# A sixth load slot, lent by two buffers that are free for a while

## The diff under test

Two more slots are defined, `key_slot` in the place of the fourth natural x tile (`xn` tile 3) and `value_slot` at 128 KB of the overlay area, where u's rounded own columns lay and the gate rows `g1row` come later. They are never in use together. A block may go to the first if it is issued after the last key weights are used and if its work is done before that x tile is fetched in the plan; to the second if it is issued after the last weights of the query and gate groups and its work is done before the first gate row is written. Such a block then takes the slot that was used longest ago out of six, and no longer `n % RING`. By the plan, blocks 65 to 91 have the first extra slot to choose from and blocks 100 to 134 the second, out of 161 ahead of the feed-forward part. ScalarE gets two waits: before it issues x tile 3, and before it writes the first gate row, for VectorE to have finished with the last block in the slot. The data, the order of the loads and every arithmetic instruction stay as they were.

```diff
--- before.py
+++ after.py
@@ -310,14 +310,38 @@
 FFN_BLOCK = BLOCK_AT["w", FIRST_HALF["ua", 0] // 2]
 
 
+KEY_SLOT, VALUE_SLOT = RING + MORE, RING + MORE + 1
+X_SLOT_TILE = 3
+
+
+def worked_off(n):
+
+    what, i = RING_BLOCKS[n]
+    return PLAN.index(("prep", 2 * i + 1) if what == "w" else ("ada", i))
+
+
+def extra_slot(n):
+
+    if BLOCK_AT["w", LAST_HALF["ka", AH - 1] // 2] + RING < n and worked_off(n) < PLAN.index(("x_nat", X_SLOT_TILE)):
+        return KEY_SLOT
+    if BLOCK_AT["w", LAST_HALF["q", 4] // 2] + RING < n and worked_off(n) < PLAN.index(("grow_e", 0)):
+        return VALUE_SLOT
+    return None
+
+
 def ring_slots():
 
-    late = [(FFN_BLOCK + i) % RING for i in range(RING)] + list(range(RING, RING + MORE))
-    slots, before, count, last, seen = [], [], [], {}, {}
+    slots, before, count, last, seen = [], [], [], {s: s - RING for s in range(RING)}, {}
     for n in range(len(RING_BLOCKS)):
-        s = n % RING if n < FFN_BLOCK else late[(n - FFN_BLOCK) % (RING + MORE)]
+        if n < FFN_BLOCK:
+            extra = extra_slot(n)
+            s = min([*range(RING)] + [extra] * (extra is not None), key=lambda s: last.get(s, -RING))
+        else:
+            if n == FFN_BLOCK:
+                late = sorted(range(RING), key=last.get) + list(range(RING, RING + MORE))
+            s = late[(n - FFN_BLOCK) % (RING + MORE)]
         slots.append(s)
-        before.append(last.get(s))
+        before.append(last[s] if last.get(s, -1) >= 0 else None)
         seen[s] = seen.get(s, 0) + 1
         count.append(seen[s])
         last[s] = n
@@ -325,6 +349,7 @@
 
 
 SLOTS, BEFORE, SLOT_COUNT = ring_slots()
+LAST_IN = {s: n for n, s in enumerate(SLOTS)}
 
 
 def split_slots():
@@ -471,10 +496,11 @@
     S = {n: nc.alloc_semaphore(n) for n in names}
     x_in = [nc.alloc_semaphore(f"x{s}_in") for s in range(X_RING)]
     late_in = [nc.alloc_semaphore(f"late{n}_in") for n in range(LATE)]
-    landed = [nc.alloc_semaphore(f"ring{s}_in") for s in range(RING + MORE)]
+    landed = [nc.alloc_semaphore(f"ring{s}_in") for s in range(RING + MORE + 2)]
     wH += [over(f"wHmore{s}", [P, HALF], F32R, kb) for s, kb in enumerate((128, 24, 56, 64))]
     wL += [over(f"wLmore{s}", [P, HALF], F32R, kb + 4) for s, kb in enumerate((128, 24, 56, 64))]
     ring += [over(f"more{s}", [P, SLOT], F32, 8 * s) for s in range(MORE)]
+    ring += [over("key_slot", [P, SLOT], F32, 8 * X_SLOT_TILE), over("value_slot", [P, SLOT], F32, 128)]
 
     def bank(b, rows=P, cols=T):
         return ps[0:rows, b, 0:cols]
@@ -550,6 +576,11 @@
                 n = BLOCK_AT[item]
                 if BEFORE[n] is not None:
                     sp.wait_ge(*freed(RING_BLOCKS[BEFORE[n]]))
+                elif SLOTS[n] == KEY_SLOT:
+                    sp.wait_ge(S["w_used"], used_up("ka", AH - 1))
+                    sp.wait_ge(S["uw_ready"], 2)
+                elif SLOTS[n] == VALUE_SLOT:
+                    sp.wait_ge(S["w_used"], used_up("q", 4))
                 elif SLOTS[n] >= RING:
                     sp.wait_ge(S["y_step"], 8)
                 source, size = block_source(item)
@@ -679,6 +710,8 @@
 
                     act.wait_ge(S["w_used"], used_up("ka", AH - 1))
                     act.wait_ge(S["uw_ready"], 2)
+                    if i == X_SLOT_TILE:
+                        act.wait_ge(*freed(RING_BLOCKS[LAST_IN[KEY_SLOT]]))
                     act.dma_start(xn[:, i, :], x_nat[i]).then_inc(S["xn_in"], 16)
                 elif step == "expe":
                     act.wait_ge(S["hist_exp_done"], i + 1)
@@ -772,6 +805,8 @@
                            scale=mod[:, at + f:at + f + 1]).then_inc(S["diag_ready"], 1)
                 elif step == "grow_e":
                     act.wait_ge(S["grow_done"], i + 1)
+                    if i == 0:
+                        act.wait_ge(*freed(RING_BLOCKS[LAST_IN[VALUE_SLOT]]))
                     if i < 4:
                         A_(g1row[:, i * T:(i + 1) * T], bank(GROW_BANK[i % 2], Q), ACT.Identity,
                            bias=vecs[0:Q, V_ONE:V_ONE + 1]).then_inc(S["grow_ready"], 1)
```

## The program it belongs to

```python
mod = silu(c) @ w_ada + b_ada                  # 6 x 2048 values: shifts, scales, gates
u = x * (1 + sc1) + sh1
y = token_mixer(u)                             # one input projection; a gated linear attention group (4 heads)
                                               # and a dilated attention group (8 heads); one output projection
x = layer_norm(ALPHA * x + (1 + g1) * y, ln1_g, ln1_b)
u = x * (1 + sc2) + sh2
h = causal_depthwise_conv(u @ w_up)            # 2 x 5632 columns, width 3
a, g = split(h)
x = layer_norm(ALPHA * x + (1 + g2) * ((silu(g) * a) @ w_down), ln2_g, ln2_b)
```

## Baseline

| | us |
|---|---|
| time before, median of 3 runs | 962.88 |
| lowest and highest | 961.87, 963.07 |
| the profiled execution's own time | 963.01 |
| its span on the slowest core | 961.2 |
| spans of all 8 cores | 955.3 to 961.2 |
| PE busy | 840.9 |
| DVE (VectorE) busy | 845.8 |
| ACT (ScalarE) busy | 581.8 |

### Profiler output for the unedited kernel

How to read it: one execution, slowest core, us unless ns; L and a number is a source line. 1 busy time by engine, 2 the same in 40 slices (tenths; PEclk the granted TensorE clock), 3 DMA queues, 4 the chain that set the end, 5 groups by cost and what they waited for, 6 DMA issues and landing times.

```text
span 961.2 us, 10775 instructions; the slowest of 8 cores (955.3 to 961.2 us)
## 1 busy us (share of the span) xinstructions
PE 840.9 (87%) x3838; PEld 554.8 (58%) x3838; DVE 845.8 (88%) x1086; ACT 581.8 (61%) x843; POOL 11.4 (1%) x7
## 2 busy tenths in 40 slices
PE   4857878996998799979999799998987999889987
PEld 1635556784565377968875455555544555545553
DVE  5799898899899799978889799988889988878888
ACT  2311213644544555547677599887776877977774
POOL 0000000000000000000000000000004000000000
PEclk9978999998998999989999899999999999999999
DMA  8999999999999999999999999999999999999993
GB/s 274 335 335 330 332 337 341 338 337 338 341 341 334 342 338 311 326 345 324 328 341 342 341 327 342 346 336 334 343 346 328 344 343 340 337 343 342 338 329 130
DMA packets 46782, 317.11 MB, mean 330 GB/s; under 512 B 5285, under 2 KB 5607, under 8 KB 10244
## 3 DMA queue, kind: packets, MB, share of 16 engines
q1 hardware_dynamic: 45506, 311.32, 95.6%
q10 hardware_dynamic: 1223, 5.11, 1.6%
HBM read 315.62 MB, written 0.52 MB: 329 GB/s over the span
## 4 chain that ended last, share of the span: by engine, by line
DVE 40%; DMA 39%; PE 12%; ACT 5%; issue 4%; SPq 0%; ACTq 0%; DVEq 0%
DMA ring<-w_stream 34%; DVE wL L881 15%; PE ps L1188 12%; DVE ring L889 11%; DVE wLmore L881 5%; DMA ring<-w_ada_t 4%; ACT wH L607 3%; DVE tmp L931 1%; DVE uL L936 1%; DVE zL L1067 1%; DVE yc L1165 1%; DVE yc L1171 1%; ACT u2f L824 1%; DVE wsum L1033 0%; DVE prod L1179 0%
## 5 line engine op out<-in xcount | busy, mean ns | idle before, releaser
L881 DVE TENSOR_TENSOR wL<-ring,wH 128x1024 fp32r<-128x1024 f32 (+1 forms) x230 | 268.4, 1211 | 56.8 <-ACT wH L607 56.2
L607 ACT ACTIVATE wH<-ring 128x1024 fp32r<-128x1024 f32 (+1 forms) x230 | 230.9, 1045 | 118.9 <-DMA ring<-w_stream 106.4
L889 DVE CUSTOM_DVE_ANT_0 ring<-ring,csil 128x2048 f32<-128x2048 f32 x96 | 217.9, 2285 | 15.2 <-ACT csil L598 9.3
L1188 PE MATMUL ps<-uH,wH 128*128 128x512 f32 x208 | 88.9, 427 | 46.0 <-DVE uL L936 31.1
L881 DVE TENSOR_TENSOR wLmore<-ring,wHmore 128x1024 fp32r<-128x1024 f32 x68 | 85.2, 1302 | 9.6 <-ACT wHmore L607 9.3
L1188 PE MATMUL ps<-uL,wH 128*128 128x512 f32 x208 | 87.4, 420 | 0.0
L1188 PE MATMUL ps<-uH,wL 128*128 128x512 f32 x208 | 87.2, 419 | 0.0
L881 DVE TENSOR_TENSOR wLmore<-more,wHmore 128x1024 fp32r<-128x1024 f32 x64 | 75.1, 1221 | 5.8 <-ACT wHmore L607 5.7
L610 ACT ACTIVATE uH<-tmp,mod 128x512 fp32r<-128x512 f32 x16 | 11.6, 723 | 110.4 <-DVE tmp L931 110.4
L1188 PEld LDWEIGHTS ps<-uH,wH 128*128 128x128 f32 x208 | 41.0, 197 | 64.6 <-issue 35.8
L1188 PE MATMUL ps<-wHmore,u2H 128*66 128x512 f32 x176 | 72.1, 410 | 6.1 <-DVE wLmore L881 6.1
(11 more groups left out here) (230 smaller groups left out, 1493.8 us busy)
## 6 DMA issues: line engine op xcount, KB each, us to landing
ring<-w_stream SPq DMA_DIRECT2D x137, 1024.0 KB, 16.2
ring<-w_ada_t SPq DMA_DIRECT2D x96, 1024.0 KB, 11.8
more<-w_stream SPq DMA_DIRECT2D x48, 1024.0 KB, 20.8
ring<-w_first SPq DMA_DIRECT2D x8, 912.0 KB, 11.4
xk<-x_t SPq DMA_DIRECT2D x16, 256.0 KB, 11.3
xn<-x_nat ACTq DMA_DIRECT2D x4, 1024.0 KB, 11.7
ring<-w_stream SPq DMA_DIRECT2D x8, 512.0 KB, 19.9
out<-outf SPq DMA_DIRECT2D x2, 256.0 KB, 2.0
```

Of the source, the lines that this page charges most:

```text
L607: A_(split_half(i)[0][:, 0:size], raw, ACT.Copy).then_inc(S["w_hi"], 1)
L881: V.tensor_tensor(lo[:, 0:size], raw, hi[:, 0:size].bitcast(F32), ALU.subtract)\
L889: V.tensor_tensor_reduce(out=slot[:], in0=slot[:], in1=csil[:], scale=1.0, scalar=0.0, op0=ALU.mult, op1=ALU.add, accum_out=mod[:, i:i + 1])\
L1188: return nc.tensor.matmul(out_, lhsT, rhs, start=first, stop=last, skip_group_check=True)
```

## A guess before measuring

Loads were taken to bound the kernel where the change acts. Filling DMA holes worth 2.8 to 3.2 us, taken as 2.9 us, with no cost priced for ScalarE's two waits, gave 960.0 us, range 957.2 to 963.2 us.

## Timing with the edit

Change in run time: +0.77%.

| | before | after |
|---|---|---|
| median time, all 11 executions of each | 962.88 us | 973.19 us |
| ratio, 95% interval | | 1.0077 (1.0056 to 1.0098) |
| the profiled execution's own time | 963.01 us | 973.5 us |
| its spans, core 0 to 7 | 957.8, 958.5, 961.0, 957.9, 957.5, 955.3, 956.1, 961.2 | 968.6, 971.7, 963.0, 960.9, 957.8, 960.6, 955.9, 959.5 |

It is nearer to 1 than the quotient of the two medians (1.0107), since three of the eight executions of the changed kernel that are left took only 964.8 to 966.7 us. The predicted range, 957.2 to 963.2 us, does not hold the result, and the sign was wrong too.

What follows compares the result with a forecast made beforehand.

Steps and rivals of the forecast that it cites:

- the sign: Whole kernel: faster by over 0.2% had a chance of 0.62, within 0.2% 0.30, slower by over 0.2% 0.08.
- what is added are two waits of ScalarE: Before x tile 3: 9.8 us of slack, more than ScalarE will wait; before the gate row: should have been met already.
- The strongest way to the other side: VectorE's own work bounds the stretches; ScalarE's new waits delay later splits by 1 to 2 us: 964.5 us, no separate chance.
- the holes at 360 to 380 and 450 to 460 us: DMA runs dry while VectorE is full; one spare block covers each gap alone, gaining 2.8 to 3.2 us, taken as 2.9.
- what the queue gains should reach the end: Later stages wait for loads again, so the 2.8 to 3.2 us gained should shorten the whole time.
- The fourth x tile: Issued at 316.0 us, landed by 327.8 us at most, first matmul at 337.6 us: 9.8 us of slack.

## Afterwards

### Why the prediction was wrong

**The cause of the loss: one wait in front of the whole stream of loads.** All weights come over one queue, and SyncE issues the loads in one fixed order. Before, a load waited only until VectorE had finished with an old block. The change sends a block, number 65 in the order, to the new slot in the place of the fourth x tile. That memory still holds data which the last key matmul reads, so SyncE first waits for that matmul. On the slowest core of the profile after the change it waits from about 212 to 232.5 us, 5.1 us of it put down to ScalarE's rounding of u's own columns and 15.4 us to TensorE. The five loads behind block 65 go to the ring, not to that slot, and still have to wait. The blocks already in flight last until about 220 us, and then the DMA share is 0.02 over 10 us, and VectorE, without blocks to work on, is busy for 0.78 of the 10 us after that. The kernel before with nothing added but this wait of SyncE took 975.19 us against 970.36 (ratio 1.0066, 1.0039 to 1.0093), and the changed kernel with the slot's first use nine blocks later took 970.65 us against 970.36 (ratio 0.9997, 0.9981 to 1.0013). So the wait is enough for a loss of this size, and without it the loss is gone. Those two kernels were measured on another chip than the changed kernel (973.19 us against 962.88, ratio 1.0077), each against its own baseline.

**The step that failed.** The prediction said that what is added are two waits of ScalarE, and priced only those. It passed over the two lines of the diff with which SyncE waits for `used_up("ka", AH - 1)` and `uw_ready`. The trace of before has what is needed to price them: the time at which the stream of loads reaches block 65, and the time at which the last key matmul ends. On its core 1:

```profile
213.64 0.33 SPq L557 DMA_DIRECT2D ring<-w_ada_t  x1
222.96 0.39 PE L1188 MATMUL ps<-uL,wH 128*128 128x512 f32 x1
```

The first line is the load of block 65, the second the last key matmul. Over the eight cores the load is issued at 213.6 to 215.4 us and the matmul ends at 220.9 to 224.9 us, which makes a wait of 6 to 10 us. In the changed kernel the wait is longer still, 10 to 21 us: the stream arrives at about 210 to 212 us, as it has no VectorE instruction to wait for, and the matmul ends at 220.1 to 232.5 us. The blocks in flight cover about 8 us of it, from 212 to 220 us on the slowest core. The strongest way to the other side was given as ScalarE's waits delaying the splits, for 964.5 us; the two kernels that kept such waits without SyncE's early one stayed within 0.2% of before (ratios 0.9997 and 0.9998), so nothing of that size shows.

**Why 10 us and not 4.** With SyncE's wait alone added to the kernel before, the median span of a core grew by 3.65 us (965.8 to 969.45 us). But the time is that of the slowest of eight cores, and the wait ends with TensorE's work. On two cores of the changed kernel's profile TensorE's granted clock was 0.77 in the mean from 60 to 210 us, most of it 0.81, below its upper level of 2.4 GHz (1.00); the key matmuls of the slower one ended at 232.5 us, where a core at 1.00 needed until 222.0 us. Their DMA engines idled 14.0 and 15.1 us around the hole, those of the other cores 2.8 to 7.3 us, and they ended at 968.6 and 971.7 us, the others at 955.9 to 963.0. Of the eight executions of the changed kernel, three with no core under a mean clock of 0.94 took 964.8 to 966.7 us, and five with such cores 972.6 to 973.6 us. The Trainium skill, in "TensorE: Matmul & The Clock Gate", section "Seeing it yourself", tells of a current limiter that takes a whole die to 13/16 of 2.4 GHz once three of its cores run dense matmuls. The figure agrees with the 0.81 measured here, but the reach does not: from 210 to 225 us the low clock held two cores of a die while the other two stood at 1.00.

**The clock is not the cause by itself.** The same low clock is found without the change: of the 200 core spans of the kernel before, 51 had a mean clock under 0.935, and their median was 966.8 us against 965.5 us at 0.94 or more, 1.3 us. In the changed kernel the same two groups, of 16 and 48 spans, have medians of 969.9 and 960.6 us, 9.3 us. The 200 spans are from the second chip and those of the changed kernel from the first; on the second chip the kernel before with SyncE's wait added has 976.9 and 969.05 us (10 and 62 spans), 7.85 us. When the new slot was first used nine blocks later, a core whose clock was 0.81 from 210 to 240 us had DMA shares of 1.02, 0.98 and 0.99 there. So in this stretch the stream of loads covers a slower TensorE as long as the loads wait for VectorE only, and the new wait hands TensorE's delay on to it. It does not hold everywhere: the same core, and the other one at 0.81 beside it, had a hole of about 3 us from 310 to 320 us.

**The gain: the holes were filled, but they were worth half of what was forecast.** The prediction had one more block in flight fill the holes at 360 to 380 and 450 to 460 us, for 2.9 us. They are filled: the shares on one core went from 0.88, 0.92 and 0.92 to 1.00, 0.99 and 1.00. But the size was read on one core, that of the longest span and of nearly the largest holes. Over 340 to 500 us the DMA engines idled 3.3 us on it, 1.3 to 3.4 us on the eight cores and 2.2 us in the mean, and 0.2 to 1.4 us, 0.75 us in the mean, were left after the change. That makes 1.5 us, and the changed kernel with the slot under the gate rows alone, without the one under the x tile, shortened the median span of a core by 1.35 us. In the time of the slowest core this is lost in the spread (ratio 0.9998, 0.9982 to 1.0014): the step from the queue to the end, "what the queue gains should reach the end", did not hold for the metric. The Trainium skill, in "Perfetto Trace Analysis", section "Optimization Strategy", says that a gap which keeps returning on the engine that should be full can mean too few buffers. The holes at 360 to 380 us agree with it, since a sixth slot closed them; their worth was small.

**What held.** The fourth x tile was no problem: on a core at a high clock of the changed kernel it was issued at 317.9 us and its loads landed within 12.2 us, and its first matmul ran at 339.7 us. On the slowest core the three times are 330.5, 12.0 and 352.7 us, so the slack is about 10 us on both.

### What to carry to other kernels

A buffer lent to a stream of loads brings with it a wait for whoever used that memory last, and on an in-order queue everything behind stands still with it: for each new slot, compare the time at which the stream would reach its first use with the time at which the old reader ends, on the slowest core, and let the first use come after that end. Look also at which engine frees it: a stream that so far waited for one engine only takes on the delays of the second. Size a hole in the DMA on all cores, not on the one that the profile happens to show.

### What the runs showed of the hardware

TensorE's granted clock was not the same on the cores of one chip nor in repeated executions of one program: about a quarter of all core spans had a mean under 0.935. Where a profile shows such a core, it is at about 0.8 for a hundred microseconds and more, early in the program on some cores (60 to 225 us) and late on others (720 to 860 us). How much it costs depends on what waits for TensorE in that stretch: between the median spans of cores with a low and a high mean clock lie 1.3 us in the kernel before, and 7.85 us in the same kernel on the same chip with one wait of the load queue for TensorE.

Two chips differed by 0.8% on the kernel before (962.88 and 970.36 us). In the profiles of the first the loads of a core ran at 339 to 341 GB/s in the mean from 500 to 900 us, in those of the second at 336 to 338 GB/s.
